# Layer 0 of a hybrid backbone: four x buffers, moved adaLN rows, another tap schedule, gates in pairs

### What does this kernel compute?

```python
shift, scale, gate = silu(c) @ w_ada + b_ada          # also for layer 1: the adaLN "rows"
h = rms_norm(x, norm_g) * (1 + scale) + shift         # first norm, 18 tiles of 128 tokens
u = h @ w_in                                          # a_val, a_gate, q, k, v, z
q, k = axial_rope(rms_norm(q)), axial_rope(rms_norm(k))
y_b = softmax(q k^T / 8) v                            # dense attention over 2304 keys
y_a = silu(layer_norm(dwconv31(a_val * sigmoid(a_gate)) + conv_b))
y = concat(y_a, y_b) * silu(z)
x = x + gate * (y @ w_out)                            # output stage
# then layer 1's norm of the new x, in the same stage
```

### What does the change do?

Both norms get four x buffers (`XS2`, `XB`), in the first norm from space of a former weight slot, which leaves one slot instead of two for the row weights. Two of the adaLN row products of a block move to the steps `cc` 0 and 3 of the next block's convolution part, on all engines. The cosine and sine tables are loaded ahead of tiles 4 to 7. ScalarE squares a tile two steps ahead instead of one. Taps go to every third step from step 20, and a job that would end near a unit's end pushes the next one 7 steps past it. In the output stage the gate products of a channel pair (c and 4 + c) are made together with one tile, one pair per tile; there are three `HB1` buffers, the transposes run one tile later, and the layer-norm statistics of the next block move to the middle of a block.

```diff
@@ first norm
     def xslot(ph, t):
         if ph == 'norm0':
-            return t if t < 4 else t % 2
-        return t % 2 if ph == 'out0' else t % 3
+            return t % 4
+        return t % 4 if ph == 'out0' else t % 3
...
     def sp_x0(sp, t):
-        if t >= 4:
-            sp.wait_ge(nm_hb, t - 1 if t >= 6 else t - 3)
+        if t in (6, 7):
+            sp.wait_ge(ad_pe, 8)
+        elif t >= 4:
+            sp.wait_ge(nm_hb, t - 3)
         sp.dma_start(out=xn0(t), in_=xsrc(0, t)).then_inc(d_x[xslot('norm0', t)], 16)
@@ row weights: one slot
-            pool.wait_ge(ar_pe, r - 1)
+            pool.wait_ge(ar_pe, r)
...
@@ pool_l0
-            if b < 3:
-                pool_row_load(pool, 2 * b + 2)
-                pool_row_load(pool, 2 * b + 3)
+            if b >= 1:
+                pool_row_load(pool, 2 * b - 1)
+                pool_row_load(pool, 2 * b)
+        pool_row_load(pool, 7)
@@ sp_l0
-        sp_x0(sp, 4)
-        sp_x0(sp, 5)
         sp.dma_start(out=COS, in_=rope_d[0]).then_inc(d_rope, 16)
         sp.dma_start(out=SIN, in_=rope_d[1]).then_inc(d_rope, 16)
...
+        for t in range(4, 8):
+            sp_x0(sp, t)
+        sp_row_bias(sp, 0)
+        for b in range(5):
+            for cc in range(4):
+                t = 4 * b + 8 + cc
+                if t < NT:
+                    sp_x0(sp, t)
+                if b >= 1 and cc in (0, 3):
+                    sp_row(sp, 2 * b - 2 + cc // 3)
...
@@ pe_l0, in the loop over cc; DVE likewise with dve_row
+                if b >= 1 and cc in (0, 3):
+                    pe_row(pe, 2 * b - 2 + cc // 3)
...
-            if b < 4:
-                pe_row(pe, 2 * b)
-                pe_row(pe, 2 * b + 1)
@@ act_l0
-                if t + 1 < NT:
-                    act_square0(act, t + 1)
+                if t + 2 < NT:
+                    act_square0(act, t + 2)
@@ taps
-    tap_part = {24 + 2 * (4 * i + r): (i, r) for i in range(len(TAPJOBS)) for r in range(4)}
+    tap_part, step = {}, 20
+    for i in range(len(TAPJOBS)):
+        for r in range(4):
+            tap_part[step] = (i, r)
+            step += 3
+        done = step - 3
+        step = max([step] + [e + 7 for e in unit_end.values() if done - 4 <= e <= done + 1])
@@ sp_out0
-            if t >= 2:
-                sp.wait_ge(nm_hb, NT + t - 1)
-            sp.dma_start(out=XT[t % 2], in_=xsrc(0, t)).then_inc(d_x[t % 2], 16)
+        def load(t):
+            if t >= 4:
+                sp.wait_ge(nm_hb, NT + t - 3)
+            sp.dma_start(out=XB[t % 4], in_=xsrc(0, t)).then_inc(d_x[t % 4], 16)
...
@@ pe_out0
             for j in range(4):
-                gate(b, 2 * j)
-                gate(b, 2 * j + 1)
+                gate(b, j)
+                gate(b, 4 + j)
                 t = 4 * (b - 1) + j
-                if t >= 2:
-                    turn(t - 2)
+                if t >= 3:
+                    turn(t - 3)
                 if t >= 0:
                     project(t)
-            if b + 1 < 5:
-                stats(b + 1)
+                if j == 1 and b + 1 < 5:
+                    stats(b + 1)
@@ dve_out0
         for b in range(5):
-            centre(b, 0)
-            centre(b, 1)
             for j in range(4):
                 t = 4 * (b - 1) + j
-                if j == 2:
-                    gate(b, 0)
-                    gate(b, 1)
-                if j == 3:
-                    gate(b, 2)
-                    gate(b, 3)
+                if j < 3:
+                    centre(b, j + 1)
+                gate(b, j)
                 if t >= 0:
                     residual(t)
+                if j == 2 and b + 1 < 5:
+                    stats(b + 1)
                 if t >= 1:
                     modulate1(t - 1)
-            if b + 1 < 5:
-                stats(b + 1)
+                if j == 3 and b + 1 < 5:
+                    centre(b + 1, 0)
```

More of the change, by code:

```diff
@@ L246, in build @@
     BROW = YTf[:, 17408:18432].bitcast(F32)
+    XS2 = [YTf[:, 8192:10240].bitcast(F32), YTf[:, 10240:12288].bitcast(F32)]
     A0 = [GATE[:, 0, :], A0X]
@@ L252, in build @@
     d_ss = [sem(f"shift_scale{i}_landed") for i in range(4)]
-    d_rw, d_ar = sem("rows32_landed"), [sem("ada_slot0_landed"), sem("ada_slot1_landed")]
+    d_rw, d_ar = sem("rows32_landed"), sem("ada_slot_landed")
     ad_pe, ad_s, ad_a, ad_g = sem("ada0_products"), sem("ada0_shift_out"), sem("ada0_scale_out"), sem("ada0_gain")
@@ L276, in xn0 @@
     def xn0(t):
-        return XEXTRA[t - 2] if t in (2, 3) else XT[t % 2]
+        if t % 4 < 2:
+            return XT[t % 4]
+        return XEXTRA[t - 2] if t < 4 else XS2[t % 4 - 2]
     def wsel(t):
@@ L346, in pool_setup @@
         pool_row_load(pool, 0)
-        pool_row_load(pool, 1)
         pool.dma_start(out=CCSC[:], in_=ccsc_d).then_inc(d_c16, 16)
@@ L427, in act_setup @@
         for t in range(4):
-            if t == 3:
-                act_square0(act, 4)
+            if t >= 2:
+                act_square0(act, t + 2)
             act_ht(act, t, t)
@@ L436, in pool_row_load, with sp_row_bias @@
         else:
-            pool.wait_ge(ar_pe, r - 1)
+            pool.wait_ge(ar_pe, r)
         l, c0 = (0, 2048 + 512 * r) if r < 2 else (1, 512 * (r - 2))
-        pool.dma_start(out=SLOT[1 + r % 2], in_=w_ada_d[l].rearrange("(k q) n -> q k n", q=128)[:, :, c0:c0 + 512]).then_inc(d_ar[r % 2], 16)
-    def sp_row(sp, r):
+        pool.dma_start(out=SLOT[1], in_=w_ada_d[l].rearrange("(k q) n -> q k n", q=128)[:, :, c0:c0 + 512]).then_inc(d_ar, 16)
+    def sp_row_bias(sp, r):
         if r == 0:
@@ L448, in sp_row @@
             sp.dma_start(out=GROW[0:2, :], in_=rows_g_d[r - 4]).then_inc(ar_b, 16)
+    def sp_row(sp, r):
         sp.wait_ge(ar_t, ROW_T[r])
@@ L455, in pe_row @@
     def pe_row(pe, r):
-        pe.wait_ge(d_ar[r % 2], 16 * (r // 2 + 1))
+        pe.wait_ge(d_ar, 16 * (r + 1))
         pe.wait_ge(pv_act, r // 2 + 1)
@@ L460, in pe_row @@
         for k in range(KC):
-            m = pe.matmul(bank(7)[0:2, :], SCB[:, k, :], SLOT[1 + r % 2][:, k, :], start=(k == 0), stop=(k == KC - 1))
+            m = pe.matmul(bank(7)[0:2, :], SCB[:, k, :], SLOT[1][:, k, :], start=(k == 0), stop=(k == KC - 1))
         m.then_inc(ar_pe, 1)
@@ L492, in build @@
     TAPJOBS = [(cc, hf, b) for cc in range(4) for hf in range(2) for b in HALVES[hf][2]]
-    tap_part = {24 + 2 * (4 * i + r): (i, r) for i in range(len(TAPJOBS)) for r in range(4)}
-    tap_at = {n: i for n, (i, r) in tap_part.items() if r == 3}
     WQ = XTB[:].bitcast(BF16).rearrange("p (a c) -> p a c", c=32)
@@ L516, in sp_l0 @@
     def sp_l0(sp):
-        sp_x0(sp, 4)
-        sp_x0(sp, 5)
         sp.dma_start(out=COS, in_=rope_d[0]).then_inc(d_rope, 16)
         sp.dma_start(out=SIN, in_=rope_d[1]).then_inc(d_rope, 16)
[L521 to L525, removed]
+        for t in range(4, 8):
[8 more added lines that the diff above has]
+                    sp_row(sp, 2 * b - 2 + cc // 3)
+                    if (b, cc) != (4, 3):
+                        sp_row_bias(sp, 2 * b - 1 + cc // 3)
         sp.wait_ge(cv_glu, 20)
@@ L582, in pe_l0 @@
                 pe.wait_ge(ar_t, ROW_T[2 * b - 1])
+                pe.wait_ge(pv_act, b)
             for j in range(bn // 128):
@@ L665, in dve_l0 @@
                 dve.tensor_tensor(GLB[:, cc, pos:pos + bn], bank(1)[:, 0:bn], SIGs[n % 2][:, 0:bn], op=ALU.mult).then_inc(cv_glu, 1)
+                if b >= 1 and cc in (0, 3):
+                    dve_row(dve, 2 * b - 2 + cc // 3)
             if b == 0:
@@ L669, in dve_l0 @@
                 rotate(5 * b + i)
-            if b < 4:
-                dve_row(dve, 2 * b)
-                dve_row(dve, 2 * b + 1)
         dve.wait_ge(d_cw4, 32)
@@ L692, in build @@
     unit_end = {st[0]: n + 1 for n, st in enumerate(STEPS0)}
+    tap_part, step = {}, 20
[5 more added lines that the diff above has]
+        step = max([step] + [e + 7 for e in unit_end.values() if done - 4 <= e <= done + 1])
+    tap_at = {n: i for n, (i, r) in tap_part.items() if r == 3}
+    assert max(tap_part) < len(STEPS0) - 4
     def pe_attn(pe):
@@ L796, in build @@
     LXN = [AR.alloc([D], F32), AR.alloc([D], F32)]
-    LSZ = [AR.alloc([4, 512], F32), AR.alloc([4, 512], F32)]
+    LSZ = [AR.alloc([512], F32), AR.alloc([512], F32)]
+    XB = [XT[0], XT[1], AR.alloc([D], F32), AR.alloc([D], F32)]
+    HB1c = AR.alloc([D], BF16)
     BSZ = [AR.alloc([512], F32), AR.alloc([512], F32)]
@@ L812, in build @@
     LSQ = [LSQa, AR.alloc([4, 512], BF16)]
-    HB1 = [HB1a, AR.alloc([D], BF16)]
+    HB1 = [HB1a, AR.alloc([D], BF16), HB1c]
     AR.off = 0
@@ L823, in sp_out0 @@
             sp.dma_start(out=GATE[:, w, :], in_=ada_rows[w, 0:1024].partition_broadcast(128)).then_inc(d_bc, 16)
-        for t in range(NT):
-            if t >= 2:
-                sp.wait_ge(nm_hb, NT + t - 1)
-            sp.dma_start(out=XT[t % 2], in_=xsrc(0, t)).then_inc(d_x[t % 2], 16)
[L828 to L831, removed]
+        def load(t):
```

(99 more changed lines are left out.)

### What did one profiled run look like?

The page is one execution under the profiler, slowest core; times in us unless marked ns, Lnnn a source line. Parts: engine busy times, 40 slices in busy tenths (PEclk is TensorE's granted clock), DMA queues, the critical chain, the costliest instruction groups (busy, mean ns, idle before and its releaser), DMA issues.

```text
span 1328.8 us, 18379 instructions; the slowest of 8 cores (1317.7 to 1328.8 us)
## 1 busy us (share of the span) xinstructions
PE 1061.4 (80%) x5972; PEld 402.5 (30%) x5972; DVE 683.0 (51%) x894; ACT 695.8 (52%) x900; POOL 90.7 (7%) x138
## 2 busy tenths in 40 slices
PE   5676686679998988989887865699698888877773
PEld 1232233342222222222333432244243333322321
DVE  0446756552324232231577766352514777676676
ACT  2253543459686867989654542222135676755121
POOL 3101011000000000000011112100100000000001
PEclk9798897889898998999998888699999999887897
DMA  9985244072131154000033334520520303020465
GB/s 173 188 182 96 54 107 64 1 120 52 32 75 43 41 98 110 19 1 1 1 111 95 96 95 114 140 24 0 72 24 1 35 14 57 1 32 1 141 191 190
DMA packets 57289, 96.07 MB, mean 72 GB/s; under 512 B 17383, under 2 KB 37319, under 8 KB 56813
## 3 DMA queue, kind: packets, MB, share of 16 engines
q0 software_dynamic: 36608, 32.18, 17.3%
q1 hardware_dynamic: 20590, 62.72, 15.6%
HBM read 100.53 MB, written 16.81 MB: 88 GB/s over the span
## 4 chain that ended last, share of the span: by engine, by line
PE 45%; DVE 23%; issue 11%; DMA 10%; ACT 8%; POOL 1%; DVEq 1%; ACTq 0%; SPq 0%; POOLq 0%
PE PS L717 7%; PE PS L706 7%; DMA XTB<-x 5%; PE PS L722 4%; PE PS L1463 4%; PE PS L738 3%; PE PS L1493 3%; ACT ARENA L1551 2%; DVE ARENA L772 2%; PE PS L1215 2%; PE PS L1223 2%; PE PS L1442 2%; PE PS L1475 2%; DVE ARENA L1027 2%; PE PS L370 1%
## 5 line engine op out<-in xcount | busy, mean ns | idle before, releaser
L760 ACT ACTIVATE ARENA<-PS 128x1024 bf16<-128x1024 f32 (+1 forms) x296 | 279.5, 1037 | 63.4 <-PE PS L706 61.1
L1551 ACT ACTIVATE ARENA<-PS 128x1024 bf16<-128x1024 f32 (+1 forms) x112 | 108.2, 993 | 72.4 <-PE PS L1475 71.8
L717 PE MATMUL PS<-ARENA 128*64 128x512 bf16 (+1 forms) x592 | 122.9, 412 | 8.6 <-DVE YT L774 8.4
L706 PE MATMUL PS<-ARENA 64*128 64x512 bf16 (+1 forms) x592 | 118.8, 395 | 8.4 <-DVE ARENA L654 7.3
L722 PE MATMUL PS<-ARENA 128*64 128x512 bf16 (+1 forms) x592 | 116.0, 388 | 2.6 <-DVE ARENA L770 2.4
L1463 PE MATMUL PS<-HT,W 128*128 128x512 bf16 (+1 forms) x416 | 100.9, 391 | 0.2 <-ACT ARENA L1528 0.2
L1493 PE MATMUL PS<-ARENA 128*128 128x512 bf16 (+3 forms) x288 | 73.7, 364 | 32.2 <-DVE ARENA L1611 31.3
L770 DVE COPY ARENA<-PS 128x512 f32<-128x512 f32 (+1 forms) x20 | 12.7, 637 | 136.3 <-PE PS L722 136.0
L886 PE MATMUL PS<-ARENA,YT 128*128 128x512 bf16 x288 | 81.9, 449 | 0.0
L1116 PE MATMUL PS<-W,YT 128*128 128x512 bf16 x256 | 62.4, 405 | 21.4 <-DVE ARENA L1138 14.3
L706 PEld LDWEIGHTS PS<-ARENA 64*128 64x128 bf16 x592 | 31.1, 93 | 131.1 <-issue 130.7
(11 more groups left out here) (196 smaller groups left out, 1599.4 us busy)
## 6 DMA issues: line engine op xcount, KB each, us to landing
XTB<-x SPq DMA_DIRECT2D x30, 512.0 KB, 4.6
YT<-w_ada POOLq DMA_DIRECT2D x12, 1024.0 KB, 15.1
xs<-ARENA SPq DMA_DIRECT2D x16, 512.0 KB, 5.3
out<-ARENA SPq DMA_DIRECT2D x16, 512.0 KB, 3.2
XTB<-xs SPq DMA_DIRECT2D x11, 512.0 KB, 5.1
ARENA<-ARENA SPq DMA_DIRECT2D x64, 82.7 KB, 2.1
ARENA<-ARENA SPq DMA_DIRECT2D x64, 65.8 KB, 2.0
W<-w_in POOLq DMA_DIRECT2D x2, 2048.0 KB, 33.6
```

Of the source, the lines that this page charges most:

```text
L706: m = pe.matmul(PSt[n % 2][:, h * 512:h * 512 + qn], KT[64 * h:64 * (h + 1), kt * 128:(kt + 1) * 128], QT[64 * h:64 * (h + 1), p, q0:q0 + ...
L717: pe.matmul(bank(4 + u % 2)[64 * h:64 * (h + 1), 0:qn], VA0[:, kt, 128 * h:128 * h + 64], PTs[n % 3][:, h, 0:qn], start=first, stop=last)
L760: act.activation(PTs[n % 3][:, :, 0:qn], PSt[n % 2][:, :].rearrange("p (a n) -> p a n", a=2)[:, :, 0:qn], AF.Exp, scale=0.125).then_inc(at ...
L1551: act.activation(PT[n % 3][:, :, 0:used], PSt[n % 2][:, :].rearrange("p (h q) -> p h q", h=2)[:, :, 0:used], AF.Exp).then_inc(ne_a, 1)
```

### How fast was the old version?

| what | value |
|---|---|
| time, median of 3 runs | 1328.96 us (1325.26 to 1363.67) |
| profiled execution | 1330.39 us, span of its slowest core 1328.8 us |
| TensorE (PE) busy | 1061.4 us, 80% of the span |
| VectorE (DVE) busy | 683.0 us, 51% |
| ScalarE (ACT) busy | 695.8 us, 52% |
| projection stage, about 66 to 289 us | chain of waits mostly VectorE, DMA and row products |
| attention, 290 to 630 us | TensorE busy 315.67 of 340 us, ScalarE 280.82 us |
| output stage, 630 to 820 us | TensorE busy 149.48 of 190 us, VectorE 132.77 us |
| granted TensorE clock, mean by core | 0.906 to 0.912 |

### What was expected?

Three stages before 820 us, each bound differently, were to gain 23 us (projections), 22 us (output stage) and 8 us (attention): 53 us, so 1329 becomes about 1276 us, 1250 to 1303 in eight of ten cases.

### Did it help?

The kernel now needs 3.0% less time.

The changed kernel takes 1286.93 us (median of 4 runs) against 1327.34 us for the kernel before: a ratio of 0.9702, 95% interval 0.9679 to 0.9725, so about 40 us faster. One of the four runs of each kernel was in a slow state and is left out of the ratio. The forecast was 1276 us, in a range of 1250 to 1303 us.

What follows compares the result with a forecast made beforehand.

Steps and rivals of the forecast that it cites:

- The forecast's step for the output stage: Output stage, 18 tiles in 190 us: TensorE becomes the limit; 60% of 2.3 us back over 16 tiles, 22 us.
- 5 us back in each of three blocks and 8 us in the first: 23 us: Projections: x loads leave the chain of waits, row products move among convolution matmuls at some cost; 23 us saved.
- the case it gave for the other side: Slower outcome, 1355 us: row-weight stalls of some 6 us in four blocks, tables costing 10 us, output stage breaking even.
- The tables ahead of the x tiles: Projections, part of the slower outcome: cosine and sine tables loaded ahead of x tiles cost 10 us more.
- The step that taps kept clear of the divisions save most of their 12.0 us of waiting, 8 us: Attention: TensorE's taps no longer wait for a bank VectorE empties only after a division; 8 us saved.

### Why was the prediction right in sum, and where it was not?

**The main cause is the output stage, and two changes that give most of it only together.** The kernel became 40 us faster (ratio 0.9702), and 31.5 us of it lie in layer 0's output stage, 216.9 to 185.4 us. With that stage's code alone in the kernel before, the stage took 186.5 us and the ratio was 0.9756. Each tile was held by two circles of about 10 us. One is load, residual, norm, next load, because a tile's norm is written into the buffer of its x (10.2 us from load to load, with the x buffers of the changed kernel put back to two). The other is projection, residual, norm, transposes, next projection, because the transposes of tile t − 2 stood ahead of the projection of tile t (701.40 − 692.03 = 9.4 us from projection to projection, with four x buffers alone). Four buffers cut the first, transposes one tile later (with a third normalised tile) cut the second:

| x buffers | transposes | gates | output stage, us |
|---|---|---|---|
| 2 | early | old | 216.9 (before) |
| 4 | early | old | 204.1 |
| 2 | later | pairs | 224.0 |
| 4 | early | pairs | 218.6 |
| 4 | later | old | 185.6 |
| 4 | later | pairs | 185.4 (after) |

One cut alone leaves the other circle to set the pace. Later transposes with two buffers were run only with gates in pairs; what they give by themselves under the old gates is not shown. The gates in pairs bring nothing that these runs show: 185.6 us without them, 185.4 us with them. Where a circle is left, the stage is longer with them than before the change (the run with early transposes and pairs also had ScalarE's statistics ahead of a copy, which that order needs).

**The forecast's step for the output stage, that four buffers, three normalised tiles and gates spread per tile make TensorE the limit, 22 us, had the direction right, the size wrong and the limit wrong for a good part of the stage.** It measured 31.5 us. The forecast divided 190 us by 18 tiles, but the stage ran some 30 us beyond that window; and it named buffers, normalised tiles and gates in one breath, so it could not say that the buffers alone are worth 12.8 us. After the change TensorE is busy 150.42 of the 185.5 us. In the middle of the stage it is nearly full, 50.78 of 54.40 us, as the forecast had it, but then 33.40 of 41.80 us (us, busy of PE, PEld, DVE, ACT, POOL, then clock, DMA share, GB/s):

```profile
694.50:748.90 54.40, 50.78 (x273) 24.34 (x273) 46.07 (x61) 30.58 (x49) 8.09 (x13) 0.97 0.34 117
748.90:790.70 41.80, 33.40 (x192) 18.44 (x191) 32.83 (x50) 18.84 (x33) 6.67 (x10) 0.88 0.37 127
```

Loads of x and of the context tiles still make up 18.5% of the stage's chain of waits, some 34 us. The issuing queue shows why (start us, us to issue, what):

```profile
703.19 0.32 SPq L857 DMA_DIRECT2D xs<-ARENA  x1
703.60 0.38 SPq L848 DMA_DIRECT2D ARENA<-x  x1
712.34 0.32 SPq L857 DMA_DIRECT2D xs<-ARENA  x1
712.75 0.38 SPq L848 DMA_DIRECT2D ARENA<-x  x1
```

The load of the next tile (L848) stands in program order behind the store of this one (L857), which waits for the residual. The load goes out 0.41 us after the store, and not when its buffer came free. That is a third circle, load, residual, store, next load. Late in the stage it sets the pace, 783.26 − 775.01 = 8.25 us per tile in the chain of waits:

```profile
775.01 4.51 DMA ARENA<-x
...
782.85 0.32 SPq L857
783.26 4.10 DMA ARENA<-x
```

A program in which store and load are apart was not tried. The Trainium skill's page Perfetto Trace Analysis, section DMA Optimizations, says that in loops it may make sense to give inputs and outputs to different DMA-capable engines. Here both stand on SyncE, and no run shows what parting them is worth.

**The step "5 us back in each of three blocks and 8 us in the first: 23 us" failed.** From the first adaLN product to the first scores the kernel went from 269.4 to 266.8 us, a gain of 2.6 us (3.7 us between the medians of four traces of the old code and three of the new). The forecast knew that a row weight load takes 15.1 us to land and that there was one slot left, and priced the stall only in the case it gave for the other side. It belonged in the likeliest case: the second row product of a block stood until its weights came, 15.61 and 10.98 us in the chain. With the weight loads of rows 1, 3, 5 and 7 left out, the stretch from the first rotation to the first scores fell from 193.8 to 177.7 us, 16.1 us (13.4 to 14.4 us against two other traces with these loads), and a block from 54.95 to 44.85 us. Without the stall that stretch is 198.8 − 177.7 = 21.1 us shorter than before the change (17.5 us against the shortest trace of the old code), where 15 us were forecast: the moved rows and the x buffers together were worth it, and the wait for row weights ate most of the gain.

TensorE's own wait for these loads is 10.4 us, in two blocks, and the single slot is not all of it:

```profile
PE PS L467 <- DMA YT<-w_ada: 10.4, 2, 8.3
```

```profile
119.82 3.50 PE PS L467 x8
...
127.10 0.20 POOL MSQ L307
...
127.44 0.50 POOL RS L309
127.94 15.61 DMA YT<-w_ada
```

The row product freed the slot at 123.32 us, but the load went out at 127.94: in GpSimd's program it stands behind the norm of the next block's last tile (L307, L309), which waited for ScalarE. In the next block the gap is 183.16 − 178.17 = 4.99 us. In the block after that the load went out 0.5 us behind the product, and TensorE did not wait for it. No run moved the load in GpSimd's order, so how the cost divides between the slot and this order stays open.

**The tables ahead of the x tiles** were priced at 10 us on the other side. They do delay the adaLN weights: TensorE waited for those twice, 15.5 us in all, where it waited once, 10.6 us:

```profile
PE PS L374 <- DMA YT<-w_ada: 15.5, 2, 10.3
```

With the tables back behind tiles 4 and 5 the stretch from the first adaLN product to the first rotation took 67.0 us in one run and 68.7 us in another, where four traces with the tables in front show 70.0 to 73.0 us: 1 to 6 us, not 10. The same bytes then held up tiles 6 and 7. That they meet at all fits the Trainium skill's page DMA: Bandwidth & Descriptors, section Issuing engines are not separate DMA queues, which says that transfers started by the scalar, sync or gpsimd engine run on the same 16 DMA engines and interleave; here the tables come from SyncE and the weights from GpSimd.

**The step that taps kept clear of the divisions save most of their 12.0 us of waiting, 8 us, was right.** The taps' wait went from 12.0 us to 0.0 and the stage from 344.6 to 334.4 us, 10.2 us. Two other waits of TensorE for VectorE grew there, from 8.4 to 9.9 us and from 2.4 to 5.3 us, so the 10.2 us are not the taps' wait alone; the rest is not traced. No run undid the taps alone; in the runs that kept the old schedule attention took 344.6 to 345.8 us, in those with the new one 333.1 to 334.4 us.

In sum 53 us were forecast and some 40 came, 44.3 us by these stages of the two traces: 20.4 us too much for the projections, partly offset by 9.5 us too little for the output stage and 2.2 us for attention. The time of 1286.93 us lies in the range partly because these errors have opposite signs.

### What carries over to other kernels?

When a wait is taken out of a loop, write down every circle that runs through the loop's engines (buffer back to load, and engine order back to the same engine) with its length; a cut pays only down to the next longest, and two cuts can be worth more than twice one (31.3 us against 12.8 us here). When a buffer is given up to make room, price the transfer that now has to fit between two uses, from its measured time to land and from what stands ahead of it on the engine that issues it, in the likeliest case. Look at the order in the issuing queue too: a load behind a waiting store is no prefetch, however many buffers it has.

### What did the runs show of the hardware that was not expected?

A stall of TensorE was paid twice. The same eight row matmuls took 3.48 us right after TensorE had stood idle for 8.31 us at a stretch, at a granted clock of 0.52 (the lower level, 1.2 GHz), and 1.82 us at 1.00 (2.4 GHz) where the products before them ran nearly without a gap (TensorE busy 11.96 of 12.10 us). Over the eight cores this stall was 5.46 to 8.31 us long, and the product behind it took 3.18 to 3.57 us on every one; behind the stall of the next block, 1.19 to 3.39 us, it took 1.89 to 2.26 us on four cores and 3.18 to 3.35 us on the other four. The windows of the two, of the kernel after and of the run without the odd rows' loads (columns as above):

```profile
143.90:147.30 3.40, 3.40 (x8) 0.83 (x8) 0.00 (x0) 0.00 (x0) 0.00 (x0) 0.52 0.00 0
```

```profile
132.90:134.70 1.80, 1.80 (x10) 0.57 (x10) 0.37 (x1) 1.67 (x2) 0.00 (x0) 1.00 0.79 241
```
